# A decoder block on eight cores: the order of work at the start of the input projection

## The edit

The third block gets one early unit instead of two, so the first pass has 15 units, not 16, and the modulation pieces of tiles 4 to 7 are spread over units 4 to 8 instead of 4 to 9. The fourth bank of the first three units is copied together with the other three. The norm weights and the mask are loaded behind the weights of unit 5 and used on VectorE at the end of unit 5's turn. The four copies of the spread condition out of the banks move from VectorE to ScalarE, between its squares of x.

```diff
-EARLY = (1, 1, 2, 2, 2, 4, 4)
+EARLY = (1, 1, 1, 2, 2, 4, 4)
...
-    for tiles, first, last in (((4, 8), 4, 10), ((8, KT), 10, LATE_FROM)):
+    for tiles, first, last in (((4, 8), 4, SECOND - 6), ((8, KT), SECOND - 6, LATE_FROM)):
...
+GAINS_AFTER = PLACE["w", 5]
...
-        if b in (0, 2, 5) and m == 0:
+        if b in (0, 3, 5) and m == 0:
             pe.wait_ge(s.h_lo_ready, k + 1)
...
-            load_pieces(sp, A, s, 0, R + 1 + len(ACT_SLOTS))
+            load_pieces(sp, A, s, 0, GAINS_AFTER)
             for q in range(3):
                 sp.dma_start(s.gain_bc[:, q, :], A.gains[q, :].partition_broadcast(P)).then_inc(gains_in, 16)
             sp.dma_start(mask, A.tabs[:, B_MASK:B_MASK + T]).then_inc(mask_in, 16)
-            load_pieces(sp, A, s, R + 1 + len(ACT_SLOTS), PROJECT_LIMIT)
+            load_pieces(sp, A, s, GAINS_AFTER, PROJECT_LIMIT)
...
                 nc.scalar.activation(square[:, k, :], xT[k // 4][:, k % 4, :], ACT.Square).then_inc(sq_done, 1)
+                for g in {7: (0,), 11: (1, 2), 15: (3,)}.get(k, ()):
+                    act.wait_ge(c_done, g + 1)
+                    nc.scalar.activation(s.c_bc[:, g * T:(g + 1) * T], s.gb[g][:, :], ACT.Copy).then_inc(s.c_spread, 1)
...
                 early = n < SECOND and u == EARLY[b] - 1
+                whole = n < 3
                 if early:
-                    for m in range(3):
+                    for m in range(4 if whole else 3):
                         keep(b, m)
...
                 split_hi(nc, act, s, n + AHEAD)
-                if early:
+                if early and not whole:
                     keep(b, 3)
...
                 nc.vector.tensor_tensor(total, total, square[:, k, :], ALU.add).then_inc(summed, 1)
-                if k % 4 == 3:
-                    g = k // 4
-                    dve.wait_ge(c_done, g + 1)
-                    nc.vector.tensor_copy(s.c_bc[:, g * T:(g + 1) * T], s.gb[g][:, :]).then_inc(s.c_spread, 1)
...
             stream(3, behind(AHEAD - 1))
-            dve.wait_ge(gains_in, 48)
-            nc.vector.tensor_scalar(s.gain_bc[:, 0, :], s.gain_bc[:, 0, :], SCALE, None, ALU.mult).then_inc(scaled, 1)
-            dve.wait_ge(mask_in, 16)
-            nc.vector.tensor_copy(s.mask_bf[:, :], mask).then_inc(scaled, 1)
             for n in range(UNIT_CMP):
...
+                if n == 5:
+                    dve.wait_ge(gains_in, 48)
+                    nc.vector.tensor_scalar(s.gain_bc[:, 0, :], s.gain_bc[:, 0, :], SCALE, None, ALU.mult).then_inc(scaled, 1)
+                    dve.wait_ge(mask_in, 16)
+                    nc.vector.tensor_copy(s.mask_bf[:, :], mask).then_inc(scaled, 1)
```

## The program it belongs to

```python
c_act = jax.nn.silu(c)
mod = c_act @ w_ada[l] + b_ada[l]                 # 2048 x 12288 weights
shift1, scale1, gate1, shift2, scale2, gate2 = jnp.split(mod, 6, axis=-1)
h = _modulate(_rms_norm(x, norm1_g[l]), shift1, scale1)   # h * (1 + scale) + shift
proj = h @ w_in[l]
...                                               # attention, output projection, MLP
```

## Baseline

| | before |
|---|---|
| median of 3 runs | 972.71 us (965.81 to 989.4) |
| profiled execution, its own time | 961.77 us |
| its span, slowest core | 960.0 us |
| spans of the 8 cores | 952.5 to 960.0 us |
| mean granted clock, die 0 and die 1 | 0.940 and 0.951 |

### Its profile

How to read it: one execution, slowest core, us unless ns; L and a number is a source line. 1 busy time by engine, 2 the same in 40 slices (tenths; PEclk the granted TensorE clock), 3 DMA queues, 4 the chain that set the end, 5 groups by cost and what they waited for, 6 DMA issues and landing times. The chain is left out here.

```text
span 960.0 us, 10787 instructions; the slowest of 8 cores (952.5 to 960.0 us)
## 1 busy us (share of the span) xinstructions
PE 873.5 (91%) x3816; PEld 680.1 (71%) x3816; DVE 789.6 (82%) x1057; ACT 511.8 (53%) x750; POOL 120.8 (13%) x79
## 2 busy tenths in 40 slices
PE   5869999999999998979787778899999999999997
PEld 3658888878777777767576546567677777777775
DVE  6798888798878887887788576688888888888887
ACT  5233333143433333342555647667677777777775
POOL 0000000000000000000495047210011111110000
PEclk9778888889999999999999989999999999999999
DMA  9979998999799999888445664797899999999994
GB/s 280 309 242 317 322 314 281 296 336 322 221 314 315 334 326 315 283 297 286 168 151 165 228 237 136 253 327 253 269 327 332 333 321 344 319 342 321 340 316 181
DMA packets 75174, 272.96 MB, mean 284 GB/s; under 512 B 8390, under 2 KB 9033, under 8 KB 74608
## 3 DMA queue, kind: packets, MB, share of 16 engines
q1 hardware_dynamic: 75024, 272.15, 86.6%
q0 software_dynamic: 96, 0.12, 0.0%
HBM read 271.59 MB, written 0.52 MB: 283 GB/s over the span
## 5 line engine op out<-in xcount | busy, mean ns | idle before, releaser
L332 ACT ACTIVATE w_hi<-w_raw 128x1024 fp32r<-128x1024 f32 x174 | 183.2, 1060 | 209.2 <-DMA w_raw<-in_weights 156.7
L338 DVE TENSOR_TENSOR w_lo<-w_raw,w_hi 128x1024 fp32r<-128x1024 f32 x174 | 223.7, 1298 | 71.6 <-ACT w_hi L332 68.5
L338 DVE TENSOR_TENSOR w_lo<-keys_values,w_hi 128x1024 fp32r<-128x1024 f32 x150 | 191.3, 1291 | 27.9 <-ACT w_hi L332 22.4
L332 ACT ACTIVATE w_hi<-keys_values 128x1024 fp32r<-128x1024 f32 x150 | 159.0, 1062 | 48.4 <-PE product_bank L430 48.3
L428 PE MATMUL product_bank<-w_hi,act_hi 128*128 128x512 f32 x384 | 161.0, 419 | 22.5 <-DVE w_lo L338 11.2
L348 DVE CUSTOM_DVE_ANT_0 w_raw<-w_raw,c_spread 128x1024 f32<-128x1024 f32 x146 | 173.9, 1217 | 4.1 <-DMA w_raw<-in_ada 3.6
L429 PE MATMUL product_bank<-w_lo,act_hi 128*128 128x512 f32 x384 | 158.5, 413 | 0.0
L430 PE MATMUL product_bank<-w_hi,act_lo 128*128 128x512 f32 x384 | 158.4, 412 | 0.0
L428 PE MATMUL product_bank<-w_hi,o_hi 128*128 128x512 f32 x320 | 134.3, 420 | 10.3 <-DVE w_lo L338 5.1
L430 PE MATMUL product_bank<-w_hi,o_lo 128*128 128x512 f32 x320 | 125.5, 392 | 0.0
L429 PE MATMUL product_bank<-w_lo,o_hi 128*128 128x512 f32 x320 | 125.1, 391 | 0.0
(11 more groups left out here) (255 smaller groups left out, 1195.0 us busy)
## 6 DMA issues: line engine op xcount, KB each, us to landing
w_raw<-in_weights SPq DMA_DIRECT2D x174, 512.0 KB, 7.7
w_raw<-in_ada SPq DMA_DIRECT2D x150, 512.0 KB, 7.1
keys_values<-in_weights SPq DMA_DIRECT2D x150, 512.0 KB, 9.5
keys_values<-in_ada SPq DMA_DIRECT2D x12, 512.0 KB, 6.6
front_work<-in_ada SPq DMA_DIRECT2D x8, 512.0 KB, 8.9
keys_values<-in_x SPq DMA_DIRECT2D x3, 1024.0 KB, 9.5
act_slots<-in_ada SPq DMA_DIRECT2D x6, 512.0 KB, 19.6
front_work<-in_weights SPq DMA_DIRECT2D x3, 512.0 KB, 6.3
```

The source lines that it names most:

```text
L332: nc.scalar.activation(s.w_hi[:, n % HL], s.slots[SLOT[i]], ACT.Copy).then_inc(s.w_hi_ready, 1)
L338: nc.vector.tensor_tensor(s.w_lo[:, n % HL], s.slots[SLOT[i]], s.w_hi[:, n % HL].bitcast(F32), ALU.subtract).then_inc(s.w_lo_ready, 1)
```

## Measured

Faster: a run takes 1.5% less time than it did.

| | before | changed |
|---|---|---|
| median | 970.3 us (965.81 to 989.4, 4 runs) | 954.8 us (953.12 to 955.55, 4 runs) |
| ratio | | 0.9851 (0.9805 to 0.9898) |
| profiled execution, its own time | 961.77 us | 955.55 us |
| span, mean of the 8 cores | 956.3 us | 949.8 us |

The account below looks back on a forecast made before the run. TensorE was taken as full once running in the first 200 us and busiest in most later slices, so early gains reach the end: 6.2 + 1.3 - 1.5 = 6.0 us off 972.7 gives 966.7, rounded to 966, range 956 to 976 us.

Parts of the forecast that it names:

- The third block's second unit only changes place.: Third block, one early unit instead of two: the unit moved out of the first pass was counted as no gain or loss.
- the stretch from 100 to 120 us: Window in the first 200 us: TensorE filled by its matmuls at clock 0.81, so only removing an earlier hole wins time.
- VectorE's wait of 6.2 us for the norm weights and the mask: VectorE's chain at the start: waits of 4.63 and 0.93 us plus operations of 0.23 and 0.43 us go, gaining 6.2 us.
- TensorE gains what the chain gains: At the start, TensorE gains about what VectorE's chain gains, 6.2 us, and not its whole 7.6 us hole.
- 1.5 us given back beside five units: Sixteen modulation pieces beside five units, not six, with VectorE nearly full: short new waits, moved norm weights included, lose 1.5 us.
- The fourth bank: First block: its copy no longer hangs on VectorE's chain, but the next weights' low half does, so TensorE's 7.6 us only partly goes.
- The copies of the condition on ScalarE, put at 1.3 us: Four copies of 0.68 us each leave VectorE for ScalarE, which partly waits for x: half of 2.7 us won, 1.3 us.
- The rival of the denser start that holds a granted clock of 0.71: Clock 0.71 holds over the 160 us that ran at 0.81: costs 22.5 us, giving 989 us; slower by over 2%: 0.03.
- The base: Time of the kernel before, 972.7 us, from which the forecast gain of 6.0 us was subtracted.
- the visible hole of 7.6 us: TensorE's largest early idle time, ended at 55.56 us when ScalarE copied out the first block's fourth bank.

## Review

### Why the prediction was wrong

The prediction said 966 us (its sum gives 966.7), in a range of 956 to 976; measured were 954.8 us and a ratio of 0.9851. The direction was right, the size was not, and the largest cause was missing from it, so that the direction came out right in good part by luck.

- **"The third block's second unit only changes place."** This is the step that failed: it was put at nothing. The main cause of the gain is the order of the short units of the queries' blocks (6 matmuls each) between the long ones (24 each) late in the projection, which follows from that unit: it makes the long units of the second pass 27 instead of 26, and the short ones, with modulation pieces of `w_ada` between them, are spread evenly over them. With all else of the change in, the kernel took 0.9887 of the time before with the new order and 0.9959 with the old one; with the third block's second unit put back and only the new order kept, 0.9886, with the old order 0.997. In both pairs the medians are 5 us apart and no execution of one kernel reaches those of the other. In the kernel before, the new order alone gave 0.9954 (0.9937 to 0.9972), some 4 us, and the one early unit with the order that follows from it 0.9921, some 8 us; the intervals of these two overlap. What it acts on: in the kernel before, the transfers were busy 0.99 of 265 to 385 us, so that TensorE no longer sets the pace there, and only 0.85 of 385 to 445 us on the slowest core (0.93 in the mean of the eight), where the issue of loads waited for nothing but buffers that VectorE had still to free; in the changed kernel the last figure is 0.98. The prediction had taken the stretch from 100 to 120 us, where TensorE is full, for the whole projection.
- **VectorE's wait of 6.2 us for the norm weights and the mask.** The wait went, as forecast: VectorE had worked off its 20th piece of weights at 59.1 instead of 65.4 us, 6.3 us earlier (at 60.4 us with the move of these loads alone). But this was entered at its full size, and the move alone gave a ratio of 0.9974 (0.9947 to 1.0001), about 2.5 us. Taken out of the changed kernel, it cost 1.5 us by the medians and 4 us by the ratios (0.9931 against 0.9887). By the 40th piece the lead of the changed kernel was 2 to 3 us. Between the two, from 60 to 68 us, its eight cores got 163 GB/s in the mean (109 on the slowest), and ScalarE waited 11.32 us for weights. The moved loads are not the whole cause of that. They are issued just ahead of the weights that ScalarE waited for, those of unit 5. In the mean of the cores its wait for them was 10.7 us in the changed kernel, 4.6 us with the loads put back, 1.7 us with two early units again and the loads moved, and nothing in the kernel before. So the two parts meet there: one early unit puts the modulation pieces more densely before these weights, and the moved loads come on top.
- **TensorE gains what the chain gains.** In the two profiled executions it did not: from 33 to 240 us TensorE was idle before its products for 9.7 us in the mean of the cores, before and after. The **1.5 us given back beside five units** are the term that was too small here: new waits of 1.06, 2.00 and 2.89 us came between 74 and 98 us, 6.0 us in all.
- **The fourth bank.** That its early copy frees little, because the next unit waits for VectorE anyway, was right: without it the changed kernel took 0.987 (0.9839 to 0.9902) of the time before, as with it.
- **The copies of the condition on ScalarE, put at 1.3 us.** On the slowest cores nothing is seen at the first product, 32.48 instead of 32.40 us, but the cores differ by 2 us. In the mean of the eight the first product starts at 32.5 instead of 33.2 us, and in the traces of the experiments at 31.8 to 32.2 us with the copies on ScalarE and at 33.5 to 33.9 us with them on VectorE. So the 1.3 us were about right at this place. They did not reach the end: two pairs of kernels that differ only in this part and the fourth bank measured 0.997 and 0.9974, and 0.9931 and 0.9921. This part was not run alone.
- **The rival of the denser start that holds a granted clock of 0.71** did not come: the window from 40 to 60 us ran at 0.81, where it had been 0.71. That 0.71 was no level of its own but a mean: in the kernel before the clock was 0.81 from 40 to 52 us and 0.53 to 0.56 from 52 to 60 us, where the hole ended.
- **The base.** The change was subtracted from a median of 972.7 us. Four runs of the kernel before gave 970.3 us, and its later runs, beside the experiments, 959.3 to 962.3 us. Part of the miss in microseconds is this; the ratio is not touched by it.

How the new order keeps the ring of buffers full is not settled. In the old one two short units stand right behind the last long unit of the sixth block, in the new one ahead of it, and the end of a block brings VectorE the sums of four banks and the norms. From the 210th to the 249th piece every kernel with the old order took 66.4 to 68.4 us and every kernel with the new one 62.8 to 64.6 us. But with one early unit the old order lost most at another block's end (on the slowest core 6.0 us of TensorE's waits for VectorE's sums from 225 to 265 us, against 1.2 us), and with two early units it lost nothing like it there. Each new order also moved the modulation pieces between the units, and no run took one of these things away by itself.

By the Trainium skill, page "DMA: Bandwidth & Descriptors", section "Where 436 GB/s comes from", one core gets about 358 GB/s from HBM. The traces here stay below that: from 265 to 385 us, at a share of 0.99, the eight cores got 323 to 326 GB/s in the mean, whatever the kernel.

### What to carry to other kernels

A parameter that changes how many units of one kind there are changes every order that is computed from that number; compare the orders that the program really builds, before pricing the change. Ask of each stage which resource is full: a gain at the start need not pass through a later stage with another limit, and a hole that is closed can come back as several shorter waits. Read a share or a wait on all cores before building on it, as the slowest core can show an effect at twice its mean. Where short and long steps share one ring of buffers, try their places in the order, as that was worth more here than the visible hole of 7.6 us.

### What the runs showed of the hardware

From 60 to 68 us of the changed kernel, with three loads of 64 KB that repeat a row over 128 partitions and one of 256 KB in the stream of 512 KB pieces, the cores got 109 to 228 GB/s, at a mean share of 0.73. The changed kernel with two early units again has the same loads ahead of the same unit's weights and got 225 to 298 GB/s there, at a mean share of 0.99. So such loads need not hold the stream down; in the first kernel the transfer engines were also without work for part of the time.

The granted clock in the dense stretch from 70 to 170 us differed from execution to execution. In the kernel before it was 0.81 on all eight cores, and in the kernel with only the loads moved 0.98 to 1.00 on all eight; in the kernel with two early units and the new order it was 0.81 on two cores and 0.98 or 1.00 on the others. By the Trainium skill, page "TensorE: Matmul & The Clock Gate", Part 1 ("Seeing it yourself"), a kernel that keeps all cores busy with dense matmuls should be budgeted at 13/16 of 2.4 GHz; the trace of before agrees with its 0.81, the one with only the loads moved does not.

The clock mattered less than it might. In the profiled execution of before, cores 0 to 3 stayed at 0.81 until 225 us and cores 4 to 7 only until 181 us (core 5 fell back to 0.79 from 192 to 200 us), and yet the 249 pieces were worked off at 453 and at 450 us in the mean. That the transfers set the pace for both from there on would explain it (share 0.99 from 265 to 385 us), but no run tested it.
